# A two-layer streaming encoder with routed experts: gathers ahead, ranks by three products, packed scores, and picks summed on TensorE

### What is the reference?

```python
h = x * (1.0 + sc_a) + sh_a
q, k, v, u = jnp.split(h @ w_in, [...], axis=-1)
p = jax.nn.softmax(s, axis=-1)
a = p[:, :, 0] - lam * p[:, :, 1]
o = _rms_norm(a @ v, subln_g) * (1.0 - lam_init)
glu = u_a * jax.nn.sigmoid(u_g)
cv = jax.nn.silu(_layer_norm(conv31(glu), conv_ln_g, conv_ln_b))
x = _layer_norm(ALPHA * x + g_a * (concat([o, cv]) @ w_out), ln1_g, ln1_b)
h = x * (1.0 + sc_f) + sh_f
scores = jax.nn.softmax(h @ w_router)
...
combine = one_hot(idx) * w_sel / sum(w_sel)
act = silu(h @ w_gate[e]) * (h @ w_up[e]) * combine
x = _layer_norm(ALPHA * x + g_f * (act @ w_down[e]), ln2_g, ln2_b)
```

### What does the change do?

1. The score products read q's 64 channels and the same 64 of k directly, one half from partitions 0 to 63, the other from 64 to 127. `q_pad` and POOL's copies go.
2. The combination adds the second map, times the ratio of the sums and lambda, to the unscaled first one. The first map's reciprocal is kept per head and applied in ACT's copy of the output, which becomes four instructions.
3. The head steps stand one item later.
4. From the projection to the logits the tiles go in the order 0, 1, 2, 4, 3.
5. The ranks are three products: the mask of all tiles with the strictly lower matrix, running sums over the tiles with ones, and the totals.
6. The slot table: weights of the picks are formed after it, and the token's number is multiplied into the shorter 0/1 rows.
7. Gathers have a landing buffer for each of three kinds of block and a count of turns for each (`turned`). POOL waits for DVE's turn of the same kind's last tile, not for a landing. It reads the table before it waits for the slot list.
8. PE waits for w_down's slot at `down`, and reads the next blocks' entries between up and down of a streamed tile.
9. The two picks are weighted and summed by PE with two diagonal matrices that ACT forms from the weights; DVE reads the sum from PSUM. `prepare_lambda` moves ahead of DVE's last tile.

```diff
+ORDER = [0, 1, 2, 4, 3]
...
-        landing = [reg_m[:, 1536 + b * Q:1536 + (b + 1) * Q] for b in range(2)]
+        landing = [reg_m[:, at:at + Q] for at in (1536, 1536 + Q, 4352, 4352 + Q)]
+        landing_of = {"s0": (0,), "s1": (1,), "r": (2, 3)}
...
-                def gather(buffers, at):
-                    i, n = base + at, len(buffers)
-                    pool.wait_ge(tok_done, i + 1)
+                def gather(c, turn, at):
+                    i, buffers = base + at, landing_of[c]
+                    n, first = len(buffers), buffers[0]
+                    pool.wait_ge(turned[c], turn + 1)
...
-                    pool.wait_ge(gathered, (i + n) * LANDED)
-                    pool.sem_inc(pool_held, 1)
...
-                    A(out_row[0:ROWS[t], :], bank(6 + t % 2)[0:ROWS[t], :], ACT.Copy).then_inc(out_row_done, 1)
+                    for h in range(HEADS):
+                        c = slice(h * P, (h + 1) * P)
+                        ins = A(out_row[0:ROWS[t], c], bank(6 + t % 2)[0:ROWS[t], c], ACT.Copy, scale=row_inv[0:ROWS[t], t % 2, h:h + 1])
+                    ins.then_inc(out_row_done, 1)
...
-                        A(mixed[0:r, t % 3, :], picked[t % 4][0:r, 0, :], ACT.Copy, scale=pick[0:r, 2, t:t + 1]).then_inc(pick_scaled, 1)
+                        if t >= 2:
+                            act.wait_ge(picked_read, TILES * l + t - 1)
+                        for k in range(TOP):
+                            ins = A(weight_diag[0:r, t % 2, k, 0:r], ident[0:r, 0:r], ACT.Copy, scale=pick[0:r, 2 + k, t:t + 1])
+                        ins.then_inc(pick_scaled, 1)
...
-                    seq(V.reciprocal(row_inv[0:r, b, :], row_sum[0:r, b, :]))
+                    V.reciprocal(row_inv[0:r, t % 2, i % 4:i % 4 + 1], row_sum[0:r, b, 0:1])
+                    seq(V.reciprocal(row_max[0:r, b, 0:1], row_sum[0:r, b, 1:2]))
+                    seq(V.scalar_tensor_tensor(out=row_max[0:r, b, 1:2], in0=row_max[0:r, b, 0:1], scalar=lam_e[0:r, 5:6],
+                                               in1=row_sum[0:r, b, 0:1], op0=ALU.mult, op1=ALU.mult))
...
-                    V.tensor_scalar(attn[0:r, b, 0:keys], prob[0:r, b, 0, 0:keys], row_inv[0:r, b, 0:1], None, ALU.mult)
-                    seq(V.tensor_scalar(row_inv[0:r, b, 1:2], row_inv[0:r, b, 1:2], lam_e[0:r, 5:6], None, ALU.mult))
...
-                    if i >= 4 and i % 4 == 0:
+                    if i >= 5 and i % 4 == 1:
                         head_squares(i // 4 - 1)
...
+                V.memset(prefix[:, 0, :], 0.0)
+                seq(V.tensor_copy(prefix[:, 1, :], mask[:, 0, :]))
+                for t in range(1, TILES - 1):
+                    seq(V.tensor_tensor(prefix[:, t + 1, :], prefix[:, t, :], mask[:, t, :], ALU.add))
+                V.tensor_tensor(prefix[:, 5, :], prefix[:, 4, :], mask[:, 4, :], ALU.add).then_inc(prefix_ready, 1)
...
-                    dve.wait_ge(gathered, (i + len(buffers)) * LANDED)
+                    dve.wait_ge(gathered[c], (turn + 1) * (len(buffers) * LANDED))
...
+                    dve.wait_ge(tok_done, i + len(buffers) + 1)
+                    dve.sem_inc(turned[c], 1)
...
-                    V.scalar_tensor_tensor(out=row, in0=picked[t % 4][0:r, 1, :], scalar=pick[0:r, 3, t:t + 1], in1=row,
-                                           op0=ALU.mult, op1=ALU.add).then_inc(picked_read, 1)
-                    dve.wait_ge(picked_read, TILES * l + t + 1)
-                    seq(V.tensor_tensor(row, row, gate2_bc[0:r, s, :], ALU.mult))
+                    V.tensor_tensor(row.rearrange("p (n c) -> p n c", n=2), pair[t % 2][0:r, :, :],
+                                    gate2_bc[0:r, s, :].rearrange("p (n c) -> p n c", n=2), ALU.mult).then_inc(gated2, 1)
...
+                    if l + 1 < DEPTH and t == 3:
+                        prepare_lambda(l + 1)
...
-                        ins = mm(pair[b][0:r, m, 0:keys], q_pad[:, i % 4, m, 0:r], kt[:, h, 0:keys], start=True, stop=True)
+                        half = slice(HD * m, HD * m + HD)
+                        ins = mm(pair[b][0:r, m, 0:keys], q_t[half, h, COL[t]:COL[t] + r], kt[half, h, 0:keys], start=True, stop=True)
...
                 def down(buffer, b, at, first):
                     i = base + at
+                    pe.wait_ge(landed[buffer[2]], LANDED * fills[buffer[2]])
...
+                            for ahead in range(k + 1, min(k + (2 if n % 2 == 0 else 3), N_BLOCKS)):
+                                following[ahead] = block_of_table(pe, ahead)
...
+                for t in range(TILES):
+                    r = ROWS[t]
+                    pe.wait_ge(pick_scaled, TILES * l + t + 1)
+                    picks_landed(pe, l, t)
+                    if t >= 2:
+                        pe.wait_ge(gated2, TILES * l + t - 1)
+                    for n in range(2):
+                        for k in range(TOP):
+                            ins = mm(pair[t % 2][0:r, n, :], weight_diag[0:r, t % 2, k, 0:r], picked[t % 4][0:r, k, n * 512:(n + 1) * 512],
+                                     start=(k == 0), stop=(k == TOP - 1))
+                    ins.then_inc(picked_read, 1)
```

More of the change, by code:

```diff
@@ L343, in build @@
         index_now = sem("index_now")
-        gathered = sem("gathered")
+        gathered = {c: sem(f"gathered_{c}") for c in landing_of}
+        turned = {c: sem(f"turned_{c}") for c in landing_of}
         tok_done = sem("tok_done")
```

206 lines of the change are left out of this document (101 added, 105 removed).

### Where does the old version spend its time?

One profiled execution on the slowest core, in us unless ns is written; L12 is line 12 of the kernel. 1 busy time (PEld: TensorE's weight loads), 2 busy tenths in 40 slices (PEclk: granted clock), 3 DMA queues, 4 the chain that ended last, 5 costly groups with the idle time before them and its releaser, 6 DMA issues.

```text
span 1660.7 us, 31384 instructions
## 1 busy us (share of the span) xinstructions
PE 1258.5 (76%) x12191; PEld 701.2 (42%) x12191; DVE 721.0 (43%) x1477; ACT 374.9 (23%) x931; POOL 186.7 (11%) x336
## 2 busy tenths in 40 slices
PE   3899988699449887897169998877972888787750
PEld 1454544344425553454045454443451544344430
DVE  1499446537522221121658972563654221112118
ACT  0100145400113322222120013452010222222221
POOL 0000011100011111111200001210000121111120
PEclk8899989789569999999579999997965999999985
DMA  9866210320476888779785522005044885992972
GB/s 337 325 231 227 73 67 14 111 114 38 163 282 257 332 346 350 303 270 405 260 303 203 203 86 73 19 10 202 38 171 159 345 331 201 408 387 87 349 288 95
DMA packets 114342, 351.49 MB, mean 212 GB/s; under 512 B 8926, under 2 KB 9352, under 8 KB 114238
## 3 DMA queue, kind: packets, MB, share of 16 engines
q1 hardware_dynamic: 95406, 290.80, 46.1%
q0 software_dynamic: 14272, 46.85, 7.9%
q10 hardware_dynamic: 4560, 12.46, 2.2%
HBM read 320.80 MB, written 29.28 MB: 211 GB/s over the span
## 4 chain that ended last, share of the span: by engine, by line
PE 51%; DVE 21%; DMA 14%; issue 5%; ACT 4%; SPq 3%; DVEq 1%; POOLq 1%; POOL 0%; ACTq 0%
PE pair L1652 15%; PE pair L1445 9%; PE pair L1596 7%; DMA reg_m<-h_scratch,slot_now 6%; PE pair L1663 6%; DVE reg_m L995 3%; DVE ring L995 3%; DMA ring<-in_w_down 2%; PE pair L1432 2%; DMA ring<-in_w_gate 2%; PE pair L1547 1%; PE pair L1608 1%; DVE row_max L1025 1%; DMA reg_w<-in_w_ada 1%; PE pair L1517 1%
## 5 line engine op out<-in xcount | busy, mean ns | idle before, releaser
L1652 PE MATMUL pair<-ring,reg_m 128*32 128x256 f32 x4672 | 280.4, 400 | 70.2 <-DVE reg_m L1300 48.1
L1652 PEld LDWEIGHTS pair<-ring,reg_m 128*32 128x32 f32 x4672 | 158.1, 115 | 189.0 <-issue 102.9
L1305 DVE TENSOR_TENSOR reg_m<-reg_m,pair 128x128 f32<-128x128 f32 x95 | 27.3, 287 | 404.0 <-ACT reg_m L845 404.0
L853 ACT ACTIVATE reg_m<-pair 32x256 f32<-32x256 f32 x380 | 142.6, 375 | 179.3 <-PE pair L1663 114.7
L1445 PE MATMUL pair<-ring,reg_w 128*128 128x512 f32 x384 | 175.7, 605 | 5.7 <-DVE ring L963 5.7
L1663 PE MATMUL pair<-ring,reg_m 128*32 128x256 f32 x2336 | 134.5, 380 | 17.7 <-DVE reg_m L1309 17.7
L1432 PE MATMUL pair<-reg_w,ring 128*128 128x512 f32 x256 | 119.4, 621 | 7.8 <-DMA ring<-in_w_in 5.1
L1596 PE MATMUL pair<-ring,reg_m 128*128 128x512 f32 x256 | 115.6, 614 | 0.0
L1300 DVE STREAM_TRANSPOSE reg_m<-reg_m 128x256 f32<-128x256 f32 x95 | 58.3, 637 | 121.1 <-DMA reg_m<-h_scratch,slot_now 87.8
L1445 PEld LDWEIGHTS pair<-ring,reg_w 128*128 128x128 f32 x384 | 73.2, 194 | 87.2 <-issue 83.7
L1663 PEld LDWEIGHTS pair<-ring,reg_m 128*32 128x32 f32 x2336 | 74.7, 110 | 72.1 <-DVE reg_m L1309 24.9
(11 more groups left out here) (301 smaller groups left out, 1391.2 us busy)
## 6 DMA issues: line engine op xcount, KB each, us to landing
ring<-in_w_gate SPq DMA_DIRECT2D x18, 2048.0 KB, 9.6
ring<-in_w_up SPq DMA_DIRECT2D x18, 2048.0 KB, 13.2
ring<-in_w_down SPq DMA_DIRECT2D x18, 2048.0 KB, 11.3
reg_w<-in_w_gate SPq DMA_DIRECT2D x14, 2048.0 KB, 11.0
reg_w<-in_w_up SPq DMA_DIRECT2D x14, 2048.0 KB, 11.5
reg_w<-in_w_down SPq DMA_DIRECT2D x14, 2048.0 KB, 11.1
ring<-in_w_ada SPq DMA_DIRECT2D x12, 2048.0 KB, 12.8
ring<-in_w_in SPq DMA_DIRECT2D x10, 2048.0 KB, 10.3
```

What stands on the lines that cost most here:

```text
L853: ins = A(y_row[b][:, q * Q:(q + 1) * Q], bank(2 + b)[q * TILE:(q + 1) * TILE, 0:Q], ACT.Copy)
L1305: V.tensor_tensor(act_row[b], silu_g[b], bank(b)[:, P:2 * P], ALU.mult).then_inc(act_done, 1)
L1652: ins = mm(bank(b)[q * TILE:(q + 1) * TILE, 0:2 * P].rearrange("p (s c) -> p s c", s=2), tok_t[b][:, k, :], both[:, :, c:c + P], start=(k ...
```

### How fast was the old version?

| | |
|---|---|
| median of 3 runs (lowest, highest) | 1668.84 us (1661.1, 1670.25) |
| the profiled execution, its own time | 1663.4 us |
| span of the profile | 1660.7 us |
| PE, DVE, ACT, POOL busy | 1258.5, 721.0, 374.9, 186.7 us |
| DMA | 351.49 MB, mean 212 GB/s |
| mean granted clock of TensorE | 0.883 |

### What happened to the run time?

Faster: a run takes 5.2% less time than it did.

The changed kernel takes 1579.47 us, median of 4 runs (1576.81 to 1580.1); the kernel before, on the same chip, 1666.45 us. The ratio is 0.9477, with a 95% interval from 0.9446 to 0.9509. The profiled execution has a span of 1575.1 us after 1660.7, so 85.6 us went where 103 were forecast.

| stretch | before, us | after, us | difference |
|---|---|---|---|
| start to the first score product, layer 0 | 232.61 | 236.85 | +4.2 |
| last down of layer 0 to the first score product of layer 1 | 250.46 | 247.26 | -3.2 |
| attention: first score product to first output projection | 107.36, 107.04 | 95.04, 95.96 | -23.4 |
| output projection to DVE's last step on the mask | 95.19, 94.37 | 95.36, 94.33 | +0.1 |
| router: mask to the first up | 38.64, 39.40 | 31.50, 31.52 | -15.0 |

The account below looks back on a forecast made before the run. PE was taken to bound the expert loops, its waits counting in full. Loops 57, router 19.8, attention 24, end 2.2 and between layers 0 sum to 103 us off 1663.4, giving 1560 us, range 1538 to 1596.

Parts of the forecast that it names:

- Expert loops: Both expert loops: gathers ahead, later w_down wait and moved table reads save 57 us, bounds 40 and 64.
- were ACT early: Expert loops: DVE's added wait and increment ahead of `activate` cost nothing, or 0.1 us per tile, 10 us, if ACT came early.
- Router: Mask to first up: faster ranks, shorter products and earlier table reads save 9.9 us per layer, 19.8 in both.
- POOL's earlier reads: Router, after the slot table: four of six table reads come before the wait, saving 2.4 us per layer, bounds 0 and 4.
- Attention: Later head steps, shorter combination and half-row scores save 12 us per layer, 24 in both; bounds 5 and 17 per layer.
- The rival that PE runs empty at each change of rows: Attention scores: draining at switches between 64-row and 128-row products would lose 14 of the 24 us; within a rival of 0.12.
- Ends: After layer 1's loop: PE's weighted sum of the picks spares DVE steps, saving 2.2 us, bounds -1 and 5.
- Between the layers: Between the layers: DVE may stand some 5 us for the modulation product; 0 us gained, bounds -5 and 4.
- weights take the gathers' place: Expert loops: loads slowed to 6.5 us beside gathers leave half of the 57 us, giving 1589 us; chance 0.14.
- The gathers don't get ahead: Expert loops: POOL stands at a `turned` wait, so loops gain only some 20 us, giving 1597 us; chance 0.06.
- attention gives little: Attention: drained modes or the root's longer wait leave 4 us per layer, giving 1576 us; chance 0.12.
- For the low clock: An expert loop: PE held at 1.2 GHz doubles 265 us of its work, giving 1825 us for one loop; chance 0.02.

Follow-up runs that it names:

- one_turn: The changed kernel, but a gather is issued only after DVE has turned the tile before it; 1604.69 us, 0.9643 of the kernel before.
- w_down_first: The changed kernel, but the wait for a tile's w_down stands ahead of up again; 1599.85 us, 0.9598 of the kernel before.
- hold_down: The changed kernel, but each layer's first resident w_down load and second gather wait for the first gather's landing; 1572.27 us, 0.9454 of the kernel before.
- heads_early: The changed kernel, but with the head steps one item earlier again on every engine; 1599.92 us, 0.9604 of the kernel before.
- scores_whole: The changed kernel, but with score products of all 128 rows from POOL's padded copies; 1582.31 us, 0.9490 of the kernel before.
- edge_reads: The changed kernel, but DVE and ACT read the next block's table entries inside a tile; 1561.74 us, 0.9396 of the kernel before.
- best1: The changed kernel with DVE's and ACT's table reads inside a tile, first resident w_down held, PE's reads three and three; 1555.33 us, 0.9333 of the kernel before.
- first_alone: The changed kernel, but in each layer POOL lets the first gather land before issuing the next; 1582.64 us, 0.9530 of the kernel before.

### Why was the prediction right, and where it was not?

The prediction said 1560 us with a range of 1538 to 1596; 1579.47 lies inside, and faster had 0.96. Against the sum:

- **Expert loops, 57 counted, 47.2 measured** (29.5 and 17.7 us where 31 and 26 were to be seen). The mechanism holds: one_turn and w_down_first show both halves. The idle time before up without the first tiles fell by 46.7 us (65.0 to 18.3; the prediction's remainders make 44.5), and the low clock gave 12.0 of the 14.1 counted. The step that failed is "PE reads the table of the next blocks between up and down, where it waits for DVE anyway". In odd tiles the reads outlast that wait of 1.15 us: 6.4 us of late downs, 4.8 of them in layer 1. And no term stood for ACT's reads at a block's start: with PE no longer standing there, they make silus late, 6.1 us in sum. Together they make up the 12.1 us of new idle time before down. The bound of 10 us, "were ACT early", looked at DVE's additions alone. The handover, 0.2 us for each of 38 starts, was 8 us counted and 8.8 measured.
- **Router, 19.8 counted, 15.0 measured.** Ranks: 6.6 counted, 6.62 measured (8.95 - 2.33). The shorter products and sums: 0.9 and 0.9 (the stretch from the mask to the slot products fell by 7.5, of which 6.6 are the ranks). POOL's earlier reads: 2.4 counted, 2.5 and 2.1 measured, and the gather's landing gave all of it back, 2.9 us in layer 0 and 1.7 in layer 1. The wrong step is that the 2.4 us were taken as won, with the gather's landing as long as before: with POOL sooner, the gather is issued behind more of the resident's weights, which fill the DMA engines until 458 us. hold_down shows it.
- **Attention, 24 counted, 23.4 measured,** for mostly the reason given: the head steps, 19.5 us by heads_early. That the number is so close is luck in part. The squares' wait fell by 23.1 us and not by 32.9, and the two waits behind it grew by 4.4 and 2.4; the rest came from elsewhere. The score products lost 17.7 us of PE time (54.3 to 36.6) and no time at all. The rival that PE runs empty at each change of rows, 14 us by the prediction's rows, isn't seen either: scores_whole, with whole rows again, takes the same time. The Trainium skill, TensorEngine Tiling (Array Packing), section Tiling Modes, says that a change of the mode drains TensorE; no run here shows a price for it.
- **Ends, 2.2 counted, 1.1 measured.** DVE's saving was right (6.6 us); PE took 6.2 us for the first pick tile where 5.6 were counted, and the landing came 0.6 us later.
- **Between the layers, 0 counted, 3.2 gained.** DVE stood 1.87 us for the modulation product, where 5 were feared. PE's turn of x starts 6.7 us sooner (52.95 us after the last down, 59.68 before). But PE then waits for DVE, which has its last tile to finish before the columns (PE in the changed kernel):

```profile
802.07 4.13 PE L1437 MATMUL pair<-ident,x 128*128 128x128 f32 x24 [4.10 <-DVE ring L946]
```

So the first product behind the turn starts 1.9 us sooner (67.25 us after the last down, 69.14 before), and the other 1.3 us lie between it and the scores.
- **Not in the sum: 4.2 us lost ahead of layer 0's scores.** No edit lies there that PE waits for. The stretch from the first projection to the scores took 89.8 in the kernel before, 92.6 in the changed one, and between 89.8 and 92.8 in the experiments, without regard to the edit: that is 2.8 of the 4.2. PE ran the first 48 records there in 20.84 us before, at a granted clock of 1.00, and in 23.64 in the changed kernel, at 0.88.

The rivals: "weights take the gathers' place" was wrong as a whole (8.9 us of waits) but names the next bound, 16 to 18 us in edge_reads and best1. "The gathers don't get ahead" and "attention gives little" fall by one_turn and heads_early. For the low clock the prediction read "2.7 us of gap were enough" from the earlier trace rows, but that row shows the opposite: behind the 2.69 us at 545.23 the pair took 7.11 us, at a granted clock of 1.00. (Behind 2.71 us at 593.95 another took 8.80, at 0.81.) The low clock did not come: the loops have 0.99 and 0.98 after 0.96:

```profile
459.00:742.00 283.00, 257.89 (x4608) 154.63 (x4600) 62.47 (x143) 83.84 (x236) 47.47 (x72) 0.99 0.89 343
1211.00:1519.00 308.00, 259.24 (x4512) 161.64 (x4504) 61.52 (x140) 82.06 (x231) 48.24 (x76) 0.98 0.80 311
```

### What carries over to other kernels?

When a wait at a block's edge goes, ask what every other engine does at that edge without a record: the stretches with reads of loop bounds into registers took 1.45 us on DVE and 1.76 on ACT in the tile shown, and moving the reads to where these engines wait anyway gave 12.8 us. How long the engine waits there has to be priced too: four reads on PE did not fit into 1.15 us. A first small transfer that gates a stage should not be queued behind megabytes that are needed later: one wait on the loading queue gave 6 us. Time saved on an engine counts only if that engine ends the wait, so look for the chain before pricing its instructions, as the packed products show.

### What was unexpected of the hardware?

- A gather of 128 rows of 1 KB, alone on its queue, took 4.0 to 4.2 us from the index copy to the turn with one weight load held back (hold_down), and 6.9 to 7.3 us beside weights, with 348 to 411 GB/s moved in all (first_alone). The Trainium skill, DMA: Bandwidth & Descriptors, section Queues, rings and completion order, says that each DMA engine takes turns between the queues that have work for it, packet by packet; at half of 400 GB/s its 131 KB would need some 0.7 us (an estimate from that rule), 0.3 more than alone. The runs show 3 more: from its first packet to its last the gather took 0.3 us more in layer 0 (1.1 and 0.8), as estimated, but its first packet came 2.6 us later.
- PE's saved time in attention came with a lower clock: 0.84 and 0.82 where the halved products ran, 0.87 and 0.90 with the whole ones, and the stretch was the same. (In the other runs with halved products and the head steps in the new place it was 0.82 to 0.86.)
